# Cached K loads right behind the scores, V stores issued from ScalarE, one semaphore for each channel constant: a hybrid decoder layer on eight cores

## The chip, the cores and the metric
The kernel runs on all 8 cores of one Trainium2 chip. Each core computes 1024 of the 8192 prompt positions and 4 of the 32 sample sequences, and no core talks to another. The time is device microseconds of the slowest core.

## The reference
```python
def reference(...):                      # DEPTH = 1
    # D_MODEL 2048, 16 heads x 64, rotary; z = rms_norm(x) @ w_in (2048 x 7168)
    q, k, v, ga, u, vc, gb = _branch_inputs(xp, pos_p, norm_g[l], w_in[l], ln_g[l], ln_b[l])
    oa = _dilated_attention_prompt(q, k, v)        # windows (128,1), (512,4), (2048,16), merged
    oc = _chunk_mlp_prompt(u, vc, w_s[l], b_s[l])  # u * (masked 128x128 mix of layer_norm(gelu(vc)) + b_s)
    xp = _output(oa, ga, oc, gb, xp, w_out[l])     # x + [oa * silu(ga), oc * silu(gb)] @ w_out
    ...
    k_all = jnp.concatenate([cache_k[l], k], axis=1)   # samples: 2048 cached positions and 4 new ones
    v_all = jnp.concatenate([cache_v[l], v], axis=1)
    oa = _dilated_attention_sample(q, k_all, v_all, wb)
    ...
    return (rms_norm(xp, final_g), rms_norm(xs, final_g), k tail, v tail, k new, v new, vc new)
```

## The kernel before
Every engine runs its own program over one of two lists of events, so that the order of work is written out by hand. `ORDERP` covers the projections, `ORDERA` the attention and the gates; a last part multiplies with w_out. Everything between engines goes by semaphores.

**Projections** (to about 680 us). A core projects 24 blocks of 128 positions (16 blocks of halo, whose K and V the windows reach back to, and 8 own blocks) and one block of 16 sample rows. An `N` event is one tile on TensorE: 16 matmuls into one of two PSUM banks. An `E` event evacuates it. ScalarE does this, and then `nat_free` lets TensorE reuse the bank two tiles later. K tiles get rotary on VectorE and GpSimd. V tiles are copied to bf16 in `vbf` (two buffers) and stored to a scratch in HBM, `vscr`; for own blocks K and V tiles also go through the three buffers `of` to the outputs. ScalarE reuses `vbf` when `vscr_landed` tells that the store before the last has landed. SyncE issues those stores in the order of the tiles, together with the loads of x (`X` events) and of the rotary tables. At event `CI` SyncE waits until all stores have landed, because ln_g, ln_b and b_s are loaded into the space of these buffers; the three loads count on one semaphore, `chan_consts_in`, and all their readers wait for 48. VectorE scales by ln_g (L1019), GpSimd adds ln_b (L1230, L1234), and VectorE adds b_s to the mixed block three blocks later (`M` events). The scaled blocks go on to TensorE's mix.

**Attention** (about 685 to 1008 us). It runs over 160 units, 20 for each of 8 head pairs: `QK` (scores), exp on ScalarE, mask on VectorE, `PV`. The projections of the gates (`G`) fill TensorE between them. The samples are 32 items, two for each of 16 quarters (four sample sequences by four groups of two head pairs): `SQ` (scores against the cached K, L742) and `SP` (its PV). The cached K of a quarter comes through one transposed load (`load_cache_kt`, L1159, 512 KB) from a bf16 copy `kscr` into one of two buffers; the cached V (`load_cache_v`) comes from GpSimd. SyncE also loads V of the next head pair (`load_v`, L1272, L1274, L1277) when the fourth, twelfth and twentieth `PV` of a pair are done, each into the part of `Vt` that these have read. In `ORDERA` the event `CL` of a quarter stands behind the second `SP` of the quarter before, for both cached loads. SyncE's queue is in order: whatever waits in it holds what is behind.

Of the kernel before, what the change touches and what calls it, by code (L numbers as in the profile page):

```python
# [185 lines left out]
def order_a():  # L186
# [4 lines left out]
    for u in range(160):  # L191
# [8 lines left out]
        if ns < 32 and u >= 4 + 4.65 * ns and ns - np_ < 2:  # L200
            ev.append(('SQ', ns))
            su.append(u)
            ns += 1
        if made < len(late) and late[made][0] <= u:
            ev.append(('GY', late[made][1]))
            gyu[late[made][1]] = u
            made += 1
# [11 lines left out]
        if np_ < ns and u >= su[np_] + 3 and 2 <= gpos % 16 <= 13 and gyu.get(gpos // 16 + 2, u) < u:  # L219
            ev.append(('SP', np_, gpos // 16 + 3))  # L220
            np_ += 1
            if np_ % 2 == 0 and np_ // 2 + 1 < 16:
                ev.append(('CL', np_ // 2 + 1))
            if np_ == 32:
                ev.append(('WO', 8))
# [37 lines left out]
def build_program():  # L263
# [43 lines left out]
    with ExitStack() as es:  # L307
# [146 lines left out]
        s_xfree = sem("store_bufs_free")  # L454
        s_cin = sem("chan_consts_in")
        s_wm = sem("wm_in")
# [332 lines left out]
        def scalar_program(E):  # L789
            for ev in ORDERP:  # L790
# [25 lines left out]
                elif ev[0] == 'E':  # L816
# [12 lines left out]
                    elif p < 4:  # L829
                        if k in VSCR_OF:  # L830
                            v = VSCR_OF[k]
                            if v == 0:
                                E.wait_ge(s_v1, 2)
                            if v >= 2:
                                E.wait_ge(s_vs[v % 2], 16 * (v // 2))
                            E.activation(out=vbf[v % 2][:, :, 0:3:2, :], in_=nbank(k).rearrange("p (h e c) -> p h e c", h=4, e=2), func=AF.Copy).then_inc(s_vbf, 1)
                            if n < 16:
                                E.wait_ge(s_vbf, v + 1)
                        else:
                            E.activation(out=Vs[0:16, cc:cc + 512], in_=nbank(k)[0:16, :], func=AF.Copy).then_inc(s_vsd2, 1)  # L840
                        if k in OWN_OF:
                            o = OWN_OF[k]
                            if o >= 3:
                                E.wait_ge(s_of[o % 3], 16 * (o // 3))
                            E.activation(out=of[o % 3][0:nt, :], in_=nbank(k)[0:nt, :], func=AF.Copy).then_inc(s_vf, 1)
                            E.wait_ge(s_vf, OWNV.index(k) + 1)
                        E.sem_inc(s_natf, 1)
                    elif p < 6:
# [87 lines left out]
        def vector_program(E):  # L936
            E.wait_ge(s_gbc, 16)
            for ev in ORDERP:
# [72 lines left out]
                elif ev[0] == 'R':  # L1011
# [5 lines left out]
                    E.wait_ge(s_vrs, pos + 1)  # L1017
                    E.wait_ge(s_cin, 48)
                    E.scalar_tensor_tensor(out=vco[pos % 2][0:nt, :], in0=vcc[pos % 2][0:nt, :], scalar=sm[0:nt, c0 + 7:c0 + 8], in1=lng[0:nt, :],  # L1019
                                           op0=ALU.mult, op1=ALU.mult).then_inc(s_vco, 1)  # L1020
                elif ev[0] == 'M':
# [3 lines left out]
                    E.wait_ge(s_mix, pos + 1)  # L1025
                    if pos == 0:
                        E.wait_ge(s_kt, NKR)
                        E.wait_ge(s_rof, len(OWNK))
# [138 lines left out]
        def gpsimd_program(E):  # L1167
# [4 lines left out]
            for ev in ORDERP:  # L1172
# [51 lines left out]
                elif ev[0] == 'R':  # L1224
                    pos = ev[1]
                    b = (pos - 1) % 9
                    E.wait_ge(s_cin, 48)
                    E.wait_ge(s_vco, pos + 1)
# [7 lines left out]
            for ev in ORDERA:  # L1236
                if ev[0] == 'CL':
                    qi = ev[1]
# [40 lines left out]
        def sync_program(E):  # L1279
            E.dma_start(out=gbc, in_=norm_g.partition_broadcast(128)).then_inc(s_gbc, 16)  # L1280
            for ev in ORDERP:
# [9 lines left out]
                elif ev[0] == 'E':  # L1291
                    k = ev[1]
                    p, n, t0, nt = TILES[k]
                    cc = 512 * (p % 2)
                    if k in VSCR_OF:
                        v = VSCR_OF[k]
                        E.wait_ge(s_vbf, v + 1)
                        E.dma_start(out=vscr[n * 128:n * 128 + 128, (p % 2) * 768:(p % 2) * 768 + 768], in_=vbf[v % 2].rearrange("p h a c -> p (h a c)")).then_inc(s_vs[v % 2], 16)
                    if k in OWN_OF:
                        o = OWN_OF[k]  # L1300
                        if p < 2:
                            dst = k_own[t0:t0 + 128, cc:cc + 512] if n < 24 else k_samp[:, cc:cc + 512]
                            E.wait_ge(s_rof, OWNK.index(k) + 1)
                        else:
                            dst = v_own[t0:t0 + 128, cc:cc + 512] if n < 24 else v_samp[:, cc:cc + 512]
                            E.wait_ge(s_vf, OWNV.index(k) + 1)
                        E.dma_start(out=dst, in_=of[o % 3][0:nt, :]).then_inc(s_of[o % 3], 16)
                elif ev[0] == 'CI':
# [5 lines left out]
                    E.sem_inc(s_xfree, 1)  # L1314
                    E.dma_start(out=lng, in_=ln_g.partition_broadcast(128)).then_inc(s_cin, 16)
                    E.dma_start(out=lnb, in_=ln_b.partition_broadcast(128)).then_inc(s_cin, 16)
                    E.dma_start(out=bsb.rearrange("p g t -> p (g t)"), in_=b_s.partition_broadcast(128)).then_inc(s_cin, 16)
                    E.wait_ge(s_vsf, 1)
# [13 lines left out]
            for ev in ORDERA:  # L1332
                if ev[0] == 'PV' and ev[1] < 140 and ev[1] % 20 in (3, 11, 19):
                    E.wait_ge(s_pv, ev[1] + 1)
                    load_v(E, ev[1] // 20 + 1, ev[1] % 20 // 8)
                elif ev[0] == 'CL':
                    E.wait_ge(s_qk, SLOT_OF['SQ', 2 * ev[1] - 3] + 1)
# [155 lines left out]
```

## Time and profile before
| | us |
|---|---|
| median of 3 runs | 1150.39 |
| lowest and highest run | 1149.84, 1268.47 |
| profiled execution | 1147.87 |
| its span on the slowest core (4) | 1146.3 |
| spans of the eight cores | 1133.6 to 1146.3 |
| TensorE busy | 1006.5 (88%) |
| VectorE, ScalarE, GpSimd busy | 532.5, 453.4, 235.1 |

The profile is of one execution. A busy time is the sum of an engine's instructions; what an engine waited for stands in other views. The times inside the profile count from the first instruction of the core.

### The profile page before, as it was taken

How to read it: one execution, taken by the hardware profiler on the slowest of the kernel's cores; microseconds unless marked ns; L12 is line 12 of the kernel's file. 1: busy time of each engine (PE TensorE's matmuls, PEld its weight loads, DVE VectorE, ACT ScalarE, POOL GpSimd, SP SyncE). 2: the span in 40 equal slices, each digit the busy share in tenths (PEclk: the TensorE clock that was granted, in tenths of full speed). 3: DMA queues.
4: the chain of work that ended last, by engine and by line, in shares of the span. 5: the costliest groups of instructions: out<-in, count | busy, mean ns of one | idle time of the engine just before them, and what ended most of it. 6: DMA issues, size and time to landing. Idle time of an engine off the chain costs nothing.

```text
span 1146.3 us, 19473 instructions; the slowest of 8 cores (1133.6 to 1146.3 us)
## 1 busy us (share of the span) xinstructions
PE 1006.5 (88%) x6320; PEld 544.8 (48%) x6320; DVE 532.5 (46%) x909; ACT 453.4 (40%) x791; POOL 235.1 (21%) x248
## 2 busy tenths in 40 slices
PE   1679998999997899797999979699986988989996
PEld 1344444555443344343664446466664655634442
DVE  2565213556664360377216655436552553524333
ACT  2343223545444223444112235565663665621111
POOL 1133102222343470223104411121120111100000
PEclk9989999999998899999999979999997988999998
DMA  9986024566774369500974925999998899434431
GB/s 218 209 184 128 35 94 117 138 165 157 178 197 112 105 121 215 121 1 12 169 126 59 114 38 79 133 149 159 136 150 129 136 162 141 79 114 162 162 133 60
DMA packets 167841, 146.13 MB, mean 127 GB/s; under 512 B 88112, under 2 KB 150832, under 8 KB 162320
## 3 DMA queue, kind: packets, MB, share of 16 engines
q0 software_dynamic: 73936, 55.67, 36.4%
q1 hardware_dynamic: 93808, 89.21, 31.8%
q8 instruction: 55, 0.90, 0.3%
q14 instruction: 42, 0.34, 0.1%
HBM read 165.44 MB, written 34.93 MB: 175 GB/s over the span
## 4 chain that ended last, share of the span: by engine, by line
PE 66%; DMA 15%; DVE 7%; ACT 5%; issue 5%; POOL 1%; SPq 0%; DVEq 0%; ACTq 0%; POOLq 0%
PE ps L643 32%; PE ps L786 11%; DMA arena<-kscr 6%; PE ps L730 6%; DMA arena<-w_in 5%; PE ps L641 5%; PE ps L698 4%; PE ps L717 4%; DMA v_own<-arena 2%; PE ps L627 1%; PE ps L653 1%; ACT arena L884 1%; DMA arena<-b_s 1%; DVE arena L991 1%; DVE arena L1000 1%
## 5 line engine op out<-in xcount | busy, mean ns | idle before, releaser
L643 PE MATMUL ps<-arena 128*128 128x512 bf16 (+1 forms) x2176 | 497.5, 386 | 35.7 <-DMA arena<-w_in 10.4
L643 PEld LDWEIGHTS ps<-arena 128*128 128x128 bf16 (+1 forms) x2176 | 210.4, 99 | 287.3 <-issue 58.4
L1193 POOL TENSOR_TENSOR arena<-arena 128x512 f32<-128x512 f32 (+1 forms) x68 | 101.6, 1494 | 293.6 <-ACT arena L828 293.3
L730 PE MATMUL ps<-arena 128*128 128x352 bf16 (+1 forms) x720 | 142.8, 325 | 4.4 <-DVE arena L1123 3.6
L884 ACT ACTIVATE arena<-ps 128x512 bf16<-128x512 f32 x160 | 94.3, 593 | 102.6 <-PE ps L698 102.3
L786 PE MATMUL ps<-arena 128*128 128x512 bf16 (+1 forms) x576 | 126.3, 383 | 4.9 <-DVE arena L1127 4.9
L977 DVE TENSOR_TENSOR arena<-arena 128x256 f32<-128x256 f32 (+1 forms) x68 | 70.3, 1034 | 121.6 <-ACT arena L828 120.3
L1077 DVE TENSOR_TENSOR arena<-arena 128x512 bf16<-128x512 bf16 x160 | 67.5, 424 | 117.4 <-ACT arena L884 116.7
L698 PE MATMUL ps<-arena 128*128 128x128 bf16 (+2 forms) x296 | 102.2, 428 | 9.1 <-ACT arena L925 5.3
L815 ACT ACTIVATE arena<-ps 128x512 bf16<-128x512 bf16 (+1 forms) x68 | 39.0, 574 | 151.9 <-PE ps L653 151.5
L730 PEld LDWEIGHTS ps<-arena 128*128 128x128 bf16 x720 | 72.5, 104 | 55.2 <-issue 16.7
L717 PE MATMUL ps<-arena 128*128 128x128 bf16 (+2 forms) x736 | 86.5, 264 | 8.9 <-DVE arena L1077 3.1
L786 PEld LDWEIGHTS ps<-arena 128*128 128x128 bf16 (+1 forms) x576 | 56.1, 98 | 74.9 <-issue 7.9
L717 PEld LDWEIGHTS ps<-arena 128*128 128x128 bf16 x736 | 58.8, 113 | 28.7 <-issue 12.8
L1247 POOL CAST arena<-arena 64x4 bf16<-64x4 f32 x64 | 14.7, 229 | 268.4 <-DVE arena L1123 266.5
L828 ACT ACTIVATE arena<-ps 128x512 f32<-128x512 f32 (+1 forms) x68 | 40.2, 593 | 66.9 <-PE ps L643 61.8
L978 DVE TENSOR_TENSOR arena<-arena 128x256 f32<-128x256 f32 (+1 forms) x68 | 60.9, 895 | 0.0
L641 PE MATMUL ps<-arena 128*128 128x344 bf16 (+1 forms) x384 | 59.2, 317 | 1.8 <-ACT arena L856 1.8
L932 ACT ACTIVATE arena<-arena 128x2048 f32<-128x2048 f32 (+1 forms) x9 | 17.2, 1910 | 109.1 <-DVE arena L1138 109.1
L948 DVE SCALAR_TENSOR_TENSOR arena<-arena 128x2048 bf16<-128x2048 f32 (+1 forms) x25 | 59.0, 2360 | 2.6
L798 ACT ACTIVATE arena<-arena 128x2048 bf16<-128x2048 f32 (+1 forms) x25 | 47.7, 1908 | 26.7 <-DMA arena<-x_halo 13.2
L983 DVE TENSOR_TENSOR arena<-arena 128x512 bf16<-128x512 f32 (+1 forms) x68 | 49.2, 724 | 19.4 <-DVE arena L978 10.7
(111 smaller groups left out, 900.2 us busy)
## 6 DMA issues: line engine op xcount, KB each, us to landing
arena<-w_in POOLq DMA_DIRECT2D x10, 2048.0 KB, 23.9
arena<-x_halo SPq DMA_DIRECT2D x16, 1024.0 KB, 9.9
arena<-x_own SPq DMA_DIRECT2D x16, 1024.0 KB, 9.7
vscr<-arena SPq DMA_DIRECT2D x48, 192.0 KB, 6.5
kscr<-ck POOLq DMA_DIRECT2D x8, 1024.0 KB, 31.4
arena<-w_in POOLq DMA_DIRECT2D x8, 1024.0 KB, 16.6
arena<-cv POOLq DMA_DIRECT2D x32, 256.0 KB, 10.1
y_own<-arena SPq DMA_DIRECT2D x8, 1024.0 KB, 4.2
```

Source lines behind the costliest of these rows:

```text
L641: ins = E.matmul(out=nbank(k)[:, 0:nt], lhsT=W[:, j, b * 128:(b + 1) * 128], rhs=xnT[:, j, t0:t0 + nt], start=(j == 0), stop=(j == 15))
L643: ins = E.matmul(out=nbank(k)[0:nt, :], lhsT=xnT[:, j, t0:t0 + nt], rhs=W[:, j, :], start=(j == 0), stop=(j == 15))
L698: ins = E.matmul(out=ps_unit(u)[:, c:c + 2 * nq].rearrange("p (e q) -> p e q", e=2), lhsT=KT[:, hp, kt], rhs=QZ[hp % 2][:, :, qs], start=T ...
L717: ins = E.matmul(out=XY[:, e, oc], lhsT=Vt[:, vt, 64 * e:64 * e + 128], rhs=PTf[u % 3][:, pc], start=(u % 20 == 0 and n < 2), stop=False, ...
L730: ins = E.matmul(out=gbank(g), lhsT=WG[w % 3][:, j, cs:cs + 128], rhs=xnT[:, j, t0:t0 + nt], start=(j == 0), stop=(j == 15))
L786: ins = E.matmul(out=po[0:nt, q * 512:(q + 1) * 512], lhsT=lh, rhs=rh, start=(j == 8), stop=(j == 7))
L884: E.activation(out=PTf[u % 3], in_=ps_unit(u), func=AF.Exp, scale=SCALE).then_inc(s_exp, 1)
L948: E.scalar_tensor_tensor(out=xn[n % 2][0:nt, :], in0=xst[n % 2][0:nt, :], scalar=sm[0:nt, c0 + 3:c0 + 4], in1=gbc[0:nt, :], op0=ALU.mult, ...
L977: E.tensor_tensor(out=tm4[0:nt, :, 0, :], in0=rw4[0:nt, :, 1, :], in1=SN, op=ALU.mult).then_inc(s_rtmp, 1)
L978: E.tensor_tensor(out=tm4[0:nt, :, 1, :], in0=rw4[0:nt, :, 0, :], in1=SP, op=ALU.mult).then_inc(s_rtmp, 1)
L1077: E.tensor_tensor(out=PTf[u % 3], in0=PTf[u % 3], in1=unit_mask(u), op=ALU.mult).then_inc(s_pt, 1)
L1193: E.tensor_tensor(out=rt_.rearrange("p (h f) -> p h f", h=8)[0:nt], in0=raw_.rearrange("p (h f) -> p h f", h=8)[0:nt], in1=C, op=ALU.mult) ...
```

## The change
There are three edits.

1. The event `CL` is split. `CV`, the cached V of a quarter, stays where it was. `CK`, the cached K, stands right behind the `SQ` that reads the buffer for the last time. SyncE's wait for it (`qk_done`) is the same as before.
2. The stores of V, to `vscr` and to the outputs, are issued by ScalarE right behind the evacuation. ScalarE now waits for its own evacuation in every V tile before it issues the store; before, it did so in the halo blocks alone. K stores stay with SyncE.
3. ln_g, ln_b and b_s have a semaphore each, and each reader waits for its own constant.

```diff
@@ order_a
             ev.append(('SQ', ns))
             su.append(u)
             ns += 1
+            if ns % 2 == 0 and ns // 2 + 1 < 16:
+                ev.append(('CK', ns // 2 + 1))
...
             if np_ % 2 == 0 and np_ // 2 + 1 < 16:
-                ev.append(('CL', np_ // 2 + 1))
+                ev.append(('CV', np_ // 2 + 1))
@@ scalar_program, V tile
                             E.activation(out=vbf[v % 2][:, :, 0:3:2, :], in_=nbank(k).rearrange("p (h e c) -> p h e c", h=4, e=2), func=AF.Copy).then_inc(s_vbf, 1)
-                            if n < 16:
-                                E.wait_ge(s_vbf, v + 1)
+                            E.wait_ge(s_vbf, v + 1)
+                            E.dma_start(out=vscr[n * 128:n * 128 + 128, (p % 2) * 768:(p % 2) * 768 + 768], in_=vbf[v % 2].rearrange("p h a c -> p (h a c)")).then_inc(s_vs[v % 2], 16)
...
                             E.wait_ge(s_vf, OWNV.index(k) + 1)
+                            dst = v_own[t0:t0 + 128, cc:cc + 512] if n < 24 else v_samp[:, cc:cc + 512]
+                            E.dma_start(out=dst, in_=of[o % 3][0:nt, :]).then_inc(s_of[o % 3], 16)
@@ vector_program
-                    E.wait_ge(s_cin, 48)
+                    E.wait_ge(s_lng, 16)
...
                     if pos == 0:
+                        E.wait_ge(s_bsb, 16)
@@ gpsimd_program
-                    E.wait_ge(s_cin, 48)
+                    E.wait_ge(s_lnb, 16)
@@ sync_program, event CI
-                    E.dma_start(out=lng, in_=ln_g.partition_broadcast(128)).then_inc(s_cin, 16)
-                    E.dma_start(out=lnb, in_=ln_b.partition_broadcast(128)).then_inc(s_cin, 16)
-                    E.dma_start(out=bsb.rearrange("p g t -> p (g t)"), in_=b_s.partition_broadcast(128)).then_inc(s_cin, 16)
+                    E.dma_start(out=lng, in_=ln_g.partition_broadcast(128)).then_inc(s_lng, 16)
+                    E.dma_start(out=lnb, in_=ln_b.partition_broadcast(128)).then_inc(s_lnb, 16)
+                    E.dma_start(out=bsb.rearrange("p g t -> p (g t)"), in_=b_s.partition_broadcast(128)).then_inc(s_bsb, 16)
```

SyncE in the attention stage, before: from the last part of V for head pair 4 to that for head pair 5. `DMA_TRANSPOSE` is a cached K load (of quarters 10 and 11), the others are V loads.

```order
L1277 DMA arena<-vscr 128x4x192 [waits pv_done]
L1277 DMA arena<-vscr 128x4x192 x2
L1272 DMA arena<-vscr 128x16x192 [waits pv_done]
L1159 DMA_TRANSPOSE arena<-kscr 128x2x1024 [waits qk_done]
L1274 DMA arena<-vscr 128x9x192 [waits pv_done]
L1159 DMA_TRANSPOSE arena<-kscr 128x2x1024 [waits qk_done]
```

The same place after the change, where the lines are seven higher (L1166 is L1159):

```order
L1284 DMA arena<-vscr 128x4x192 [waits pv_done]
L1284 DMA arena<-vscr 128x4x192 x2
L1166 DMA_TRANSPOSE arena<-kscr 128x2x1024 [waits qk_done]
L1279 DMA arena<-vscr 128x16x192 [waits pv_done]
L1166 DMA_TRANSPOSE arena<-kscr 128x2x1024 [waits qk_done]
L1281 DMA arena<-vscr 128x9x192 [waits pv_done]
```

Each of the two K loads has moved ahead of one V load. So have those of quarters 2, 3, 8 and 12 to 15; those of quarters 4 to 7 and 9 stand where they stood.

ScalarE in the last run of V tiles of own blocks, before: L836 evacuates to `vbf`, L845 to `of`.

```order
L836 ACTIVATE arena<-ps 128x4x2x64 [waits nat_full,vscr_landed1]
L845 ACTIVATE arena<-ps 128x512 [waits own_out_landed0]
L836 ACTIVATE arena<-ps 128x4x2x64 [waits vf_done,nat_full,vscr_landed0]
L845 ACTIVATE arena<-ps 128x512 [waits own_out_landed1]
L836 ACTIVATE arena<-ps 128x4x2x64 [waits vf_done,nat_full,vscr_landed1]
```

After, where L840 and L849 are these two evacuations:

```order
L840 ACTIVATE arena<-ps 128x4x2x64 [waits nat_full,vscr_landed1]
L842 DMA vscr<-arena 128x768 [waits vbf_done]
L849 ACTIVATE arena<-ps 128x512 [waits own_out_landed0]
L852 DMA v_own<-arena 128x512 [waits vf_done]
L840 ACTIVATE arena<-ps 128x4x2x64 [waits nat_full,vscr_landed0]
L842 DMA vscr<-arena 128x768 [waits vbf_done]
```

Two issues have come in for each tile, the first of them between the two evacuations, with a wait for the first.

## Rows read from the trace of the kernel before
**Rows 1.** The page: the chain by engine, and the DMA engines' busy tenths in 40 slices
```profile
DMA  9986024566774369500974925999998899434431
...
PE 66%; DMA 15%; DVE 7%; ACT 5%; issue 5%; POOL 1%; SPq 0%; DVEq 0%; ACTq 0%; POOLq 0%
```
**Rows 2.** The view of the cores: span and mean granted clock
```profile
core 3: 1143.7 us, clock 0.941
core 4: 1146.3 us, clock 0.957
```
**Rows 3.** Waits, core 4 (first) and core 3: us in total, times, longest
```profile
PE ps L742 <- DMA arena<-kscr: 22.2, 3, 9.8
...
PE ps L742 <- DMA arena<-kscr: 14.3, 2, 10.6
...
DVE arena L1019 <- DMA arena<-b_s: 1.1, 1, 1.1
```
**Rows 4.** Timeline of TensorE, core 4: start, us, what, idle before it
```profile
711.76 0.36 PE L742 MATMUL ps<-arena 128*128 128x8 bf16 x8
...
744.52 0.35 PE L742 MATMUL ps<-arena 128*128 128x8 bf16 x8 [8.05 <-DMA arena<-kscr]
...
840.84 0.34 PE L742 MATMUL ps<-arena 128*128 128x8 bf16 x8
...
873.13 0.33 PE L742 MATMUL ps<-arena 128*128 128x8 bf16 x7 [9.84 <-DMA arena<-kscr]
...
969.52 0.33 PE L742 MATMUL ps<-arena 128*128 128x8 bf16 x7 [4.28 <-DMA arena<-kscr]
```
**Rows 5.** The chain in order of time, core 4: issue, us to landing
```profile
720.76 23.41 DMA arena<-kscr
...
846.07 26.72 DMA arena<-kscr
...
944.95 24.22 DMA arena<-kscr
```
**Rows 6.** Windows, core 4 (first) and core 3: busy us, then PEclk, DMA share, GB/s
```profile
740.00:750.00 10.00, 5.48 (x40) 3.63 (x41) 1.27 (x5) 0.88 (x3) 1.70 (x4) 0.50 1.30 147
...
871.00:881.00 10.00, 4.36 (x32) 2.81 (x33) 0.85 (x4) 0.74 (x2) 0.28 (x2) 0.50 0.93 147
```
**Rows 7.** Timelines of SyncE and TensorE near quarter 10, DMA issues with landing, core 4
```profile
845.46 0.52 SPq L1272 DMA_DIRECT2D arena<-vscr  x1
846.07 23.11 SPq L1159 DMA_TRANSPOSE arena<-kscr  x1
...
887.46 0.61 PE L717 MATMUL ps<-arena 128*128 128x64 bf16 x8 [0.47 <-DVE arena L1077]
...
arena<-vscr SPq DMA_DIRECT2D x8, 768.0 KB, 17.4
```
**Rows 8.** The channel constants, core 4: timelines, DMA issues with landing, the chain
```profile
463.05 0.34 SPq L1315 DMA_DIRECT2D arena<-ln_g  x1
...
474.94 1.27 DVE L1019 SCALAR_TENSOR_TENSOR arena<-arena 16x1024 f32<-16x1024 f32 x1 [7.36 <-DMA arena<-b_s]
...
arena<-ln_g SPq DMA_DIRECT2D x1, 512.0 KB, 7.5
...
463.97 10.86 DMA arena<-b_s
```
**Rows 9.** Issues held (ns, min/median/max), a wait, ScalarE's timeline; core 4, projections
```profile
L1298 SPq DMA_DIRECT2D vscr<-arena x48: 319/326/385, 105.8 to 452.8; - x48
...
L1179 POOL DMA_DIRECT2D arena<-w_in x10: 1142/1206/1255, 3.3 to 571.0; - x10
...
ACT arena L836 <- PE ps L643: 37.7, 14, 2.9
...
349.19 1.91 ACT L798 ACTIVATE arena<-arena 128x2048 bf16<-128x2048 f32 x1 [7.83 <-DMA arena<-x_own]
...
449.63 0.60 ACT L836 ACTIVATE arena<-ps 128x512 bf16<-128x512 f32 x1 [3.55 <-DMA vscr<-arena]
```

More of the change, by code:

```diff
@@ L454, in build_program @@
         s_xfree = sem("store_bufs_free")
-        s_cin = sem("chan_consts_in")
+        s_lng = sem("ln_g_in")
+        s_lnb = sem("ln_b_in")
+        s_bsb = sem("b_s_in")
         s_wm = sem("wm_in")
@@ L1236, in gpsimd_program @@
             for ev in ORDERA:
-                if ev[0] == 'CL':
+                if ev[0] == 'CV':
                     qi = ev[1]
@@ L1294, in sync_program @@
                     cc = 512 * (p % 2)
[L1295 to L1299, printed above, removed]
-                        o = OWN_OF[k]
[L1301 to L1306, printed above, removed]
+                    if k in OWN_OF and p < 2:
+                        o = OWN_OF[k]
+                        dst = k_own[t0:t0 + 128, cc:cc + 512] if n < 24 else k_samp[:, cc:cc + 512]
+                        E.wait_ge(s_rof, OWNK.index(k) + 1)
                         E.dma_start(out=dst, in_=of[o % 3][0:nt, :]).then_inc(s_of[o % 3], 16)
@@ L1335, in sync_program @@
                     load_v(E, ev[1] // 20 + 1, ev[1] % 20 // 8)
-                elif ev[0] == 'CL':
+                elif ev[0] == 'CK':
                     E.wait_ge(s_qk, SLOT_OF['SQ', 2 * ev[1] - 3] + 1)
```

## Prediction
> **What bounds the kernel now.** I read the page's chain first: TensorE holds 66% of it and transfers 15% [rows 1]. So work on TensorE sets the time, and the 15% is where it stood and waited for data. The view of the cores says which core to argue about: core 4 is the slowest by 2.6 us only, core 3 is next, and the two gain unequally [rows 2]. The waits name the largest wait of TensorE for a transfer inside the attention stage: on core 4 22.2 us in three waits for the transposed loads of cached K, on core 3 14.3 us in two [rows 3]. The timeline of TensorE places those of core 4: 8.05 us before the scores of quarter 3, 9.84 before quarter 10, 4.28 before quarter 15 [rows 4]. Behind such a wait the granted clock stands at half for some microseconds [rows 6]. Outside this stage I read the start of the LayerNorm chain [rows 8] and ScalarE in the K/V projections [rows 9], since the other two edits are there.
>
> **Cached K, issued right behind the scores.** The chain gives issue and time under way: quarter 3 issued at 720.76 and 23.4 us under way, quarter 10 at 846.07 and 26.7, quarter 15 at 944.95 and 24.2 [rows 5]. The buffers of the first two were free when the last scores of quarters 1 and 8 ended, at 712.1 and 841.2 [rows 4]; they were issued 8.6 and 4.9 us later, because SyncE stood at a V load whose own wait, for PV, ended later. The third I take to have a like head start, so that its 4.28 us are covered. The change puts nine of the fourteen later K loads ahead of such a V load; the five others keep their place. A head start can be priced in two ways.
> (a) The landing moves by the head start and no more. Then core 4 gets back 8.05 + 4.9 + 4.28 = 17.2 us.
> (b) The K load also leaves behind it the V load that was queued directly ahead. For quarter 10 that one was issued at 845.46, 0.6 us before, with 768 KB, and such loads land 17.4 us after their issue in the median [rows 7]. Then all 22.2 us go. I take (b): that the transposed load held SyncE's queue for 23.11 us [rows 7] says that it got in behind something.
> In sentences of its own: the Trainium skill, DMA: Bandwidth & Descriptors, section "Queues, rings and completion order", says that an engine consumes the descriptors of one ring in order. By it the V bytes queued ahead have to go first, and the K load gains more than its head start: 22.2 us and not 17.2.
>
> Half clock: from 740 to 750 TensorE was busy for 5.48 us at half rate, which costs 2.7 us; taken alike for the two other waits, 8 on core 4. On core 3 the long wait costs 4.36/2 = 2.2 us, and I add 1.7 for the short one as an estimate from the same rows [rows 6].
>
> What comes in return: loads that were spread over the waits lie closer together, and the DMA engines were busy for nine tenths or more in seven of the nine slices from 716 to 974 us [rows 1]. Loads that keep their place may become late. I charge 1 us per core, from 0 to 5.
> Core 4: -22.2 - 8 + 1 = -29. Core 3: -14.3 - 3.9 + 1 = -17. By (a) core 3's long wait shrinks by 4.9 us only and keeps its clock, while the short one (14.3 - 10.6 = 3.7) goes with its 1.7: -9 with the charge.
>
> The V loads that are now behind a K load are covered: the one issued at 845.46 was needed by PV at 887.46 [rows 7]. Behind a K load that starts at 841.2 and holds the queue 23.1 us it is issued at 864.3; the need moves forward with the removed wait to 877.6, so 13.3 us stay for a landing of 17.4 in the median. Once the K load is first it should hold the queue for less. Cost 0, at most 4 us; uncovered, every further microsecond is one of TensorE's.
>
> **One semaphore for each constant.** VectorE's first scaling waited 7.36 us, until b_s had landed, at 463.97 + 10.86 = 474.8; ln_g was issued at 463.05 and landed 7.5 us later, at 470.6 [rows 8]. The scaling needs ln_g alone, so it starts 4.2 us earlier. GpSimd's addition needs ln_b, issued between the two. The LayerNorm chain behind it goes from VectorE through ScalarE's bank evacuations to TensorE, so I let the 4 us through on core 4. b_s is first read three blocks later, so the new wait for it costs nothing. On core 3 the same wait is 1.1 us [rows 3]: there TensorE is behind, not the constants. I count 1.
>
> **V stores from ScalarE.** 48 stores to the scratch and 18 to the outputs leave SyncE and become 66 issues in ScalarE's stream. No row shows an issue on ScalarE. Nearest rows: the same stores hold SyncE 0.33 us each, GpSimd's weight loads hold it 1.2 us each [rows 9]. I take 0.33, because the transfer is the same one. In the halo blocks (32 stores) ScalarE waits for TensorE before an evacuation (14 such waits, 37.7 us, so 2.7 each), which hides them. In the own blocks each V tile gets two issues and one more wait between its two evacuations, some 0.8 us in all, and ScalarE is on the edge there: at 449.63 it evacuates 3.55 us late, held by a scratch store that had not landed [rows 9]. Queued behind it is the release of the PSUM bank, and TensorE waits for that two tiles later. TensorE needs some 3.5 us for a tile and ScalarE then some 2, so the loss is met once for a run of V tiles and not for each: +1.5 us, bounds 0 and 6. Against it: the load of x for which ScalarE waited 7.83 us [rows 9] stood in SyncE's queue behind two V stores. It still stands behind the K stores, which wait for GpSimd, so it gains 1 to 3 us. Net 0, from -4 to +6.
> By itself: the same page of the Trainium skill, section "Issuing engines are not separate DMA queues", says that issuing from several engines saves only the sequencer's time, as all transfers run on the same 16 engines. By it the stores land no earlier, and of the x load's gain 1 us is left; the net would be +0.5.
>
> **The sum.** Core 4: 1146.3 - 29 - 4 = 1113. Core 3: 1143.7 - 17 - 1 = 1126, and it becomes the slowest. The execution took 1.6 us more than its span (1147.87) and stands 2.5 us under the median of the runs (1150.39). 1126 + 1.6 + 2.5 = 1130; another microsecond for a core in between gives 1131, 1.7% faster. By (a) core 3 ends at 1143.7 - 9.3 - 1 = 1133, which makes 1137 or 1138.
>
> **Rivals.**
> 1. Transfers as a whole are the bound of the attention stage (0.2). For it: the row of nines, and landings of 23 to 27 us. Against: short of nine in two of nine slices, and before and behind the stage the engines stand half idle [rows 1], room that earlier issues can use. Then a wait that is removed comes back before another quarter, core 3 keeps all but 1 or 2 us, and the time is 1146. The skill's sentence on the shared 16 engines points this way.
> 2. Nothing comes back and the projections gain (0.2): no charge in the attention stage (-1), the x load 3 us earlier (-3), no further core in between (-1), so 1126. If all 7.83 us of that wait went (-5) and the timed runs lay as low as the profiled one (-2.5), 1119.
> 3. Slower: an issue on ScalarE costs as on GpSimd, 1.2 us (0.05). In the own blocks 34 issues x 1.2 = 41 us stand in the path ScalarE, PSUM bank, TensorE; if all of it counts, 1131 + 41 = 1172. It decides from 0.6 us an issue, where 34 x 0.6 = 20 eats the gain. Against it: 0.33 us in the median of 48 stores on SyncE.
> 4. V loads late behind K loads (0.05): 4 us each at quarters 10 and 15, so 1139.
>
> **Chances.** Forecast 0.5 (1131, own range 1124 to 1139). A measurement of this kernel tells about 2% from no change, and that border is at 1127.4. Faster by over 2%: rival 2 and a quarter of the forecast, 0.32. Slower by over 2%: 0.04, most of rival 3. Within: 0.64. The range goes from rival 2's 1119 to rival 1's 1146.
>
> **What would show it.** Right: TensorE's waits for K loads fall from 22.2 us to under 5, the scores of quarters 3, 10 and 15 start without a gap, VectorE's scaling waits about 3 us, for ln_g, and ScalarE's issues take 0.3 to 0.4 us. Wrong: waits of the same sum before quarters 6, 9 or 12 (rival 1), PV waiting for its V (rival 4), issues near 1 us with gaps of TensorE in the own blocks (rival 3). The forecast also fails if another core than 3 is last, or if the halo blocks, costed at nothing, show gaps of TensorE.

## The result and the profile after

| | before | after |
|---|---|---|
| median | 1150.33 us (4 runs) | 1135.84 us (4 runs, 1134.54 to 1137.61) |
| ratio, 95% interval | | 0.9898, 0.9858 to 0.9939 |
| profiled execution | 1147.87 us | 1136.83 us |
| slowest core in it | 4, 1146.3 us | 1, 1135.3 us |

Now and then an execution is some per cent slower on the cores of one die or of both, whatever the kernel, so ratios, mean spans and the medians of the experiments leave them out, here and below (of before, the run at 1268.47 us). The change makes the kernel 1.0% faster. The interval leaves out no change at all, but the gain is less than the 2% from which a difference counts here. The forecast was 1131 us, 1.7% faster.

The page, as in [rows 1]: transfers have fallen from 15% to 11% of the chain, and the row of nines in the attention stage is still there.

```profile
DMA  9997123557574449900790942999799999434431
...
PE 67%; DMA 11%; DVE 7%; issue 7%; ACT 6%; POOL 1%; ACTq 1%; DVEq 0%; POOLq 0%; SPq 0%
```

The view of the cores, as in [rows 2]. Core 3 is not the last, as forecast; core 1 is, and in the other three runs core 7 and twice core 0 were.

```profile
core 1: 1135.3 us, clock 0.962
...
core 3: 1128.7 us, clock 0.962
core 4: 1128.1 us, clock 0.966
```

The waits of TensorE for cached K (now L746), core 4 first, then core 1 (us in total, times, longest), beside [rows 3]:

```profile
PE ps L746 <- DMA arena<-kscr: 6.9, 1, 6.9
...
PE ps L746 <- DMA arena<-kscr: 8.7, 1, 8.7
```

The timeline of TensorE on core 4 at quarters 3, 10 and 15, as in [rows 4]:

```profile
738.32 0.34 PE L746 MATMUL ps<-arena 128*128 128x8 bf16 x8
...
863.32 0.35 PE L746 MATMUL ps<-arena 128*128 128x8 bf16 x8 [6.85 <-DMA arena<-kscr]
...
953.20 0.34 PE L746 MATMUL ps<-arena 128*128 128x8 bf16 x8
```

Quarters 3 and 15 start without a gap in this trace. Quarter 10 still waits, on all eight cores, for 1.7 to 8.7 us (before 5.7 to 10.6). The chain (issue, us to landing) beside [rows 5] shows why, first for core 4 and then for core 1:

```profile
833.84 29.13 DMA arena<-kscr
...
837.41 30.37 DMA arena<-kscr
```

The buffer is free at 833.2 on core 4 and the load is issued 0.6 us later, and then it is under way for 29 us, longer than the 26.7 of before. The longer landing has eaten part of the head start.

How that goes at the three quarters is seen best in the mean of the eight cores (us; a load lands "after free" that long after the last scores that read its buffer):

| quarter | before: issued after free | landed after free | wait of TensorE | changed: issued after free | landed after free | wait |
|---|---|---|---|---|---|---|
| 3 | 8.8 | 30.8 | 7.0 | 0.1 | 13.3 | 0 |
| 10 | 4.9 | 30.0 | 7.9 | 0.5 | 26.5 | 4.4 |
| 15 | 7.7 | 26.2 | 1.3 | 0.1 | 22.4 | 0 |

Only at quarter 3 did the load gain more than its head start. At quarters 10 and 15 it gained less (3.5 and 3.8 us), as it was under way longer than before. On core 4 the landings of quarters 3 and 15 took 17.7 and 19.2 us, against 23.41 and 24.22 in [rows 5]:

```profile
arena<-kscr SPq DMA_TRANSPOSE x1, 17.7
...
arena<-kscr SPq DMA_TRANSPOSE x1, 19.2
```

The channel constants, as in [rows 8]: the scaling (now L1025) waits 1.84 us, for ln_g, where it waited 7.36 us for b_s.

```profile
476.44 1.27 DVE L1025 SCALAR_TENSOR_TENSOR arena<-arena 16x1024 f32<-16x1024 f32 x1 [1.84 <-DMA arena<-ln_g]
```

ScalarE's issues, core 4 (ns, min/median/max), and its timeline at the load of x, beside [rows 9]. An issue holds ScalarE for a third of a microsecond, like SyncE, and the wait for x is 1.84 us where it was 7.83.

```profile
L842 ACTq DMA_DIRECT2D vscr<-arena x48: 326/326/351, 105.2 to 459.7; - x48
L852 ACTq DMA_DIRECT2D v_own<-arena x16: 338/344/1289, 315.6 to 460.8; - x16
...
346.32 1.91 ACT L802 ACTIVATE arena<-arena 128x2048 bf16<-128x2048 f32 x1 [1.84 <-DMA arena<-x_own]
```

Still, the K/V stage became no shorter. In its place there is a wait that the kernel before did not have. The timelines of GpSimd and TensorE on core 4:

```profile
330.10 1.11 POOL L1170 DMA_DIRECT2D kscr<-ck  x1
...
366.12 1.11 POOL L1172 DMA_DIRECT2D kscr<-ck  x1 [17.50 <-issue]
367.25 1.27 POOL L1200 TENSOR_TENSOR arena<-arena 128x512 f32<-128x512 f32 x1
...
369.80 0.58 PE L657 MATMUL ps<-arena 128*128 128x128 bf16 x4 [5.85 <-DVE arena L989]
```

L1170 and L1172 are the copies of the cached K to `kscr`, eight in all (`PC` events). GpSimd comes to the last one, stands for 17.5 us (14 to 17.5 on the eight cores) although the program has no wait on a semaphore there, and issues it at 366.1, 0.4 us after the copy before has landed (issued 330.1, landed 365.7). Only then does it add up a rotated K tile, for which VectorE and TensorE stand. The windows of TensorE show the trade (busy us of 20, then the granted clock), first the kernel with the V stores left on SyncE (run e4 below), then the changed one; core 4, 340 to 360 and 360 to 380 us:

```profile
340.00:360.00 20.00, 13.28 (x73) 0.83 0.58 172
360.00:380.00 20.00, 19.94 (x110) 1.00 0.44 110
```

```profile
340.00:360.00 20.00, 19.32 (x119) 1.00 0.55 158
360.00:380.00 20.00, 13.15 (x54) 0.74 0.37 85
```

Six microseconds were won in the first window and nearly seven lost in the second. In e4 GpSimd stood at the same copy, but TensorE was late itself, for the load of x (ScalarE, TensorE and GpSimd of e4, core 4):

```profile
350.06 1.91 ACT L802 ACTIVATE arena<-arena 128x2048 bf16<-128x2048 f32 x1 [7.62 <-DMA arena<-x_own]
...
356.60 1.01 PE L647 MATMUL ps<-arena 128*128 128x512 bf16 x2 [6.72 <-ACTq L851]
...
363.87 1.11 POOL L1170 DMA_DIRECT2D kscr<-ck  x1 [16.16 <-issue]
```

### The profile page after: what moved, and what is told of

Same layout as the page of the kernel before. It is cut to its first block, busy times and chain, and to the rows that moved or that the text cites. A ratio compares the mean times of both kernels' runs of the same rounds, so it can differ in the third digit from the quotient of the medians.

```text
span 1135.3 us, 19424 instructions; the slowest of 8 cores (1117.3 to 1135.3 us)
## 1 busy us (share of the span) xinstructions
PE 1005.1 (89%) x6320; PEld 542.5 (48%) x6320; DVE 529.8 (47%) x909; ACT 453.5 (40%) x791; POOL 235.1 (21%) x248
## 4 chain that ended last, share of the span: by engine, by line
PE 67%; DMA 11%; DVE 7%; issue 7%; ACT 6%; POOL 1%; ACTq 1%; DVEq 0%; POOLq 0%; SPq 0%
PE ps L647 31%; PE ps L790 11%; PE ps L734 6%; PE ps L702 5%; DMA arena<-w_in 5%; PE ps L645 5%; PE ps L721 4%; DMA arena<-kscr 3%; DMA vscr<-arena 2%; PE ps L631 1%; ACT arena L890 1%; PE ps L657 1%; DMA v_own<-arena 1%; DVE arena L997 1%; DVE arena L1013 1%
## 5 line engine op out<-in xcount | busy, mean ns | idle before, releaser
L647 PE MATMUL ps<-arena 128*128 128x512 bf16 (+1 forms) x2176 | 499.8, 387 | 32.9 <-DMA arena<-w_in 10.2
L734 PE MATMUL ps<-arena 128*128 128x352 bf16 (+1 forms) x720 | 140.4, 321 | 5.2 <-DVE arena L1130 4.2
L983 DVE TENSOR_TENSOR arena<-arena 128x256 f32<-128x256 f32 (+1 forms) x68 | 68.3, 1005 | 122.7 <-ACT arena L832 121.3
L989 DVE TENSOR_TENSOR arena<-arena 128x512 bf16<-128x512 f32 (+1 forms) x68 | 52.0, 765 | 27.7 <-POOL arena L1200 16.6
L631 PE MATMUL ps<-arena 128*128 128x128 bf16 (+1 forms) x400 | 28.3, 228 | 33.7 <-DVE arena L954 33.6
L984 DVE TENSOR_TENSOR arena<-arena 128x256 f32<-128x256 f32 (+1 forms) x68 | 58.1, 854 | 0.0
```

Of the source, the lines that this page charges most:

```text
L647: ins = E.matmul(out=nbank(k)[0:nt, :], lhsT=xnT[:, j, t0:t0 + nt], rhs=W[:, j, :], start=(j == 0), stop=(j == 15))
L734: ins = E.matmul(out=gbank(g), lhsT=WG[w % 3][:, j, cs:cs + 128], rhs=xnT[:, j, t0:t0 + nt], start=(j == 0), stop=(j == 15))
L983: E.tensor_tensor(out=tm4[0:nt, :, 0, :], in0=rw4[0:nt, :, 1, :], in1=SN, op=ALU.mult).then_inc(s_rtmp, 1)
L984: E.tensor_tensor(out=tm4[0:nt, :, 1, :], in0=rw4[0:nt, :, 0, :], in1=SP, op=ALU.mult).then_inc(s_rtmp, 1)
```

## Experiments

Cores differ by 10 us and more in one execution, and the slowest is a different one from run to run. So the table gives three means over the eight cores of the trace (the first gelu of the LayerNorm blocks, which ends the K/V stage; the first QK; the attention stage from there to the first product with w_out), the mean span of the cores over the timed runs (standard error 0.5 to 1.3 us), their median time, and the ratio to the kernel before, measured beside it. In the row of before, span and median are those measured beside e1 to e4, the three stage times those of its first trace. All rows but the first two are experiments; "K", "V", "S" are the three edits in the order of the change.

| kernel | gelu | first QK | attention | mean span | median | ratio (95%) |
|---|---|---|---|---|---|---|
| before | 461.8 | 677.3 | 325.2 | 1136.5 | 1148.1 | |
| changed (K, V, S) | 466.5 | 677.1 | 311.1 | 1125.0 | 1135.8 | 0.9898 (0.9858 to 0.9939) |
| e1 K | 458.6 | 674.0 | 310.7 | 1122.3 | 1132.5 | 0.9864 (0.9804 to 0.9925) |
| e2 V | 463.9 | 678.2 | 324.6 | 1139.4 | 1150.3 | 1.0016 (0.9992 to 1.0040) |
| e3 S | 457.9 | 669.5 | 322.0 | 1130.7 | 1140.9 | 0.9935 (0.9908 to 0.9962) |
| e4 K, S | 459.7 | 670.7 | 313.0 | 1119.6 | 1130.9 | 0.9841 (0.9788 to 0.9895) |
| e5 K, V, S, copy in LayerNorm | 455.8 | 676.1 | 312.6 | 1123.8 | 1136.1 | 0.9869 (0.9840 to 0.9899) |
| e6 K, S, copy in LayerNorm | 457.2 | 679.4 | 312.5 | 1130.7 | 1141.9 | 0.9921 (0.9890 to 0.9952) |
| e7 K, V late, S | 466.8 | 676.9 | 315.6 | 1126.5 | 1138.5 | 0.9899 (0.9860 to 0.9939) |
| e8 K, S, w_out later | 460.2 | 671.4 | 308.9 | 1118.9 | 1133.8 | 0.9866 (0.9823 to 0.9909) |
| e9 K, V, S, copy at 600 | 455.9 | 666.0 | 311.0 | 1116.0 | 1125.1 | 0.9802 (0.9765 to 0.9838) |
| e10 K, S, copy at 600 | 459.8 | 670.1 | 315.2 | 1119.7 | 1130.5 | 0.9836 (0.9800 to 0.9872) |
| e11 as e9, w_out later | 456.2 | 667.2 | 308.2 | 1114.8 | 1128.0 | 0.9826 (0.9775 to 0.9877) |
| e12 as e9, w_out last | 459.7 | 669.9 | 309.7 | 1117.7 | 1132.3 | 0.9837 (0.9797 to 0.9876) |

Before had a mean span of 1136.5, 1136.8 and 1136.7 us beside e1 to e4, e5 to e8 and e9 to e11, and of 1142.6 beside e12: that one is to be read by its ratio. Among kernels with the K edit and the w_out loads in their place the attention stage reads 310.7 to 315.6, so one trace settles no 2 us of it. The first QK of before, 677.3, comes from a trace in which cores 2 and 3 were 6 to 9 us later than the mean of the others; e1, with the same code up to there, has 674.0. As the kernel before itself moved by up to 6 us from one series to another, mean spans are compared safely within a series only: changed; e1 to e4; e5 to e8; e9 to e11; e12.

**e1 to e4: each edit by itself.** The K edit alone, the V edit alone, the constants alone, and K with the constants (the changed kernel less V). The core of each:

```diff
 # e1
+            if ns % 2 == 0 and ns // 2 + 1 < 16:
+                ev.append(('CK', ns // 2 + 1))
 # e2
+                            E.wait_ge(s_vbf, v + 1)
+                            E.dma_start(out=vscr[...], in_=vbf[v % 2]...).then_inc(s_vs[v % 2], 16)
 # e3
-                    E.wait_ge(s_cin, 48)
+                    E.wait_ge(s_lng, 16)
 # e4: e1 and e3
```

> The kernel before with the first edit alone: each cached K load stands right behind the scores that free its buffer; V stores stay with SyncE, one semaphore for the three constants. Theory 1 (the waits for cached K were waits for the issue order, and only quarter 10 is held by other transfers too): the attention stage, from the first QK to the first of the last products, falls by 13 to 15 us in the mean of the eight cores, as it fell from 325.2 to 311.1 us with all three edits; quarters 3 and 15 start without a gap, quarter 10 keeps 2 to 9 us; the projections stay at the 677 us of before; time 1136 to 1138 us. Theory 2 (the gain in the attention stage needs the other edits, through the times at which the cores arrive there): it falls by less than 10 us.

> The kernel before with the second edit alone: the V stores, to the scratch and to the outputs, issued by ScalarE. Theory 1 (the second issue and the wait between the two evacuations hold the release of the PSUM bank, and the edit lengthens the K/V projections): the first gelu of the LayerNorm blocks comes 4 to 7 us later than before (456 to 461 us on the undisturbed cores), the projections end about 4 us later than 677 us in the mean, time 1153 to 1156 us. Rival (the later gelu of the changed kernel came from the state of that one execution, from clocks and transfers): first gelu within 2 us of before, time 1150 +- 1.5 us. Attention stage as before, 325 us, by both.

> The kernel before with the third edit alone: a semaphore for each of ln_g, ln_b and b_s. Theory 1 (the constants gain what was predicted, and in the changed kernel the V stores took it back): the stretch from the first gelu to the first scaling falls from about 15 to about 11 us, the projections end 3 to 4 us earlier than 677 us in the mean, time 1146 to 1148 us. Rival (the gain is lost again inside the LayerNorm chain, where TensorE is behind anyway): the projections end at 677 +- 1 us, time 1149 to 1151 us.

> Edits one and three together, without the V stores on ScalarE: the changed kernel with only the second edit undone. Theory 1: both gains stand and nothing takes the constants' 3 to 4 us back: projections 673 to 674 us in the mean, attention stage 311 us, time 1131 to 1133 us, so 3 to 5 us under the changed kernel. Rival: as the changed kernel, 1135 to 1137 us.

K alone takes 14.5 us off the attention stage and 14.2 off the mean span: theory 1 holds in size, and the other edits have no part in it. One of its signs did not hold: core 5 waited at quarter 15.

V alone puts 5.3 us on the K/V stage (463.9 against 458.6 in e1, same code there but for V) and 2.9 on the mean span (standard error 0.9). Its time, 1150.3 us, is the one that the rival named, and its ratio shows no difference; that it costs something is read from the mean span and the stage alone.

The constants alone bring the first QK from 674.0 to 669.5 and the mean span down by 5.8 us. K and S together come out as expected (1130.9 us), and faster than all three edits: the mean span is 5.4 us shorter, but across two series, and the intervals of the ratios overlap (0.9788 to 0.9895, 0.9858 to 0.9939). So the change seems to hold one edit that cost about 5 us; e5 to e10 bear on it.

The times of e1 and e3 lie 4 to 6 and 5 to 7 us under what was expected; 2 us of that is a lower time of the kernel before, measured beside them.

Quarter 15 is not mended by the K edit. Its mean wait was 1.3 us before and is 0 to 2.1 us in the kernels that have the edit, here on core 2 of e4:

```profile
952.58 0.35 PE L746 MATMUL ps<-arena 128*128 128x8 bf16 x8 [11.05 <-DMA arena<-kscr]
```

That the changed kernel shows no wait there is the luck of one trace. What delays this load stays open.

**e5, e6: the copy that holds GpSimd.** The eighth copy is taken out of the K/V stage, in the changed kernel and in e4.

```diff
-            ev.append(('PC', (k - FIRST_MID) // 6))
+            if (k - FIRST_MID) // 6 < 7:
+                ev.append(('PC', (k - FIRST_MID) // 6))
+        if k == LAST_OF_P[4]:
+            ev.append(('PC', 7))
```

> The changed kernel, and the last of the eight copies of the cache that GpSimd issues (kscr from the cached K, the one for which it waited until the copy before had landed) moved from the own blocks of the K/V stage to the middle of the LayerNorm stage. Theory 3 (the earlier load of x did gain its 5 us, at 355 us, and they were lost at once at 370 us, where TensorE waits for a rotated K tile that GpSimd can add only when it is done with that issue): the gap of 5 to 6 us at 370 us is gone, the first gelu comes 4 to 6 us earlier than in the changed kernel (466.5 us in the mean of the cores), the mean span of the cores falls from 1125 to 1120 us, time 1130 to 1132 us. Rival (the loss of the V stores lies in the hold of the bank release alone): gelu within 1.5 us of 466.5, time 1135 to 1137 us.

> The same move of the last copy of the cache in the kernel with edits one and three and V stores left on SyncE. Theory 3: no gain, as there TensorE waits in that place for the load of x that stands behind the V stores (7 us at 356 us), and GpSimd's issue is over by then: first gelu 459 to 461 us in the mean as without the move, mean span 1119 to 1121 us, time 1129 to 1133 us. Rival (the copies slow the K/V stage as transfers, wherever the stores are issued): first gelu 3 us or more earlier, time 1127 us.

In e5 the gap at 370 us is gone and the gelu comes 10.7 us earlier, more than the 4 to 6 expected. In e6 it comes 2.5 us earlier, and there, as expected, the wait for x stays at 340 to 360 us. So the held copy is the main cause of the V edit's loss in the K/V stage. It is not all of it: of the 6.8 us by which the gelu of the changed kernel is later than that of e4, 1.1 are there ahead of the first V store and so are not the edit's, and 1.5 come in the halo blocks (see e7). But neither kernel got faster, since I had put the copy in a bad place. TensorE on core 4 in e5:

```profile
564.07 1.04 PE L648 MATMUL ps<-arena 128*128 128x352 bf16 x3 [6.94 <-DMA arena<-w_in]
```

The copy was issued at 517.2, ahead of the next weight pieces, and one of those landed late: all eight cores of e5 wait there for 4.4 to 9.3 us, and none of the changed kernel or of e9. From the gelu to the first QK e5 needs 9.7 us more than the changed kernel, and e6 11.2 us more than e4, and e6 is slower than e4 by 11 us in time and mean span (across two series).

**e7: the hold of the PSUM bank.** ScalarE does both evacuations, gives the bank free, and issues the stores after that.

```diff
+                        if k in VSCR_OF:
+                            E.wait_ge(s_vbf, v + 1)
                         E.sem_inc(s_natf, 1)
+                        if k in VSCR_OF:
+                            E.dma_start(out=vscr[...], ...).then_inc(s_vs[v % 2], 16)
```

> The changed kernel with ScalarE's V stores issued behind the release of the PSUM bank, that is behind both evacuations and the increment, instead of between them. Theory 2 (the hold of the release by an issue of 0.33 us and a wait costs time in the blocks from the 17th V tile on and again in the own blocks): the V tiles 17 to 34 lose 0 instead of 1.5 us against the kernel without V stores on ScalarE, the first gelu comes 2 to 3 us earlier than the 466.5 us of the changed kernel, mean span 1122 to 1123 us, time 1132 to 1134 us. Rival (only GpSimd's hold by the copy at 370 us counts): gelu at 466 +- 1 us, time 1135 to 1137 us.

Gelu at 466.8 against 466.5: nothing is gained, and the V tiles 17 to 34, where ScalarE's evacuations drift 1.5 us behind those of e4, drift in e7 as well. My theory 2 falls: issuing behind the release gains nothing in sum. Where those 1.5 us come from stays open; they are there in e2 too, against e1.

**e8: what holds cached K at quarter 10.** In e4, the w_out loads after head pair 3 go ten units later.

```diff
-        if h >= 1 and i == 4:
+        if h >= 1 and i == (14 if h == 4 else 4):
             ev.append(('WO', h - 1))
```

> The kernel with edits one and three; the loads of w_out (1.5 MB) that follow head pair 3 are issued by GpSimd ten units later, behind the cached V of quarter 11 instead of ahead of the cached K of quarter 10 on the shared transfer engines. Theory 1 (that wait, the last one left for cached K, is set by the burst of GpSimd's loads and not by SyncE's order): the cached K of quarter 10 lands 20 to 24 us after its buffer is free instead of 27 to 30, its gap falls from a mean near 4 us to under 1, and no wait of more than 1 us comes up at quarter 11 or 12: attention stage 309 to 310 us instead of 311 to 313, mean span 2 to 4 us less, time 1128 to 1131 us. Rival (the gate weights and V, which stay, set the landing): landing and gap within 1 us of before, same time.

The cached K of quarter 10 lands 13.5 to 17.8 us after its buffer is free, in the mean 15.7, where e4 has 25.5, and its gap is 0 on all eight cores. TensorE at the scores of quarter 10 on core 4, e4 and then e8:

```profile
855.51 0.35 PE L746 MATMUL ps<-arena 128*128 128x8 bf16 x8 [4.95 <-DMA arena<-kscr]
```

```profile
850.74 0.34 PE L746 MATMUL ps<-arena 128*128 128x8 bf16 x8
```

So it was w_out (1 MB as the profile counts it, one load of 512 KB and two of 256; the 1.5 MB of the expectations here and of e12 was my slip), on GpSimd's queue and on the same transfer engines, and not SyncE's order. The mean span, however, is only 0.7 us better, inside its error, and the time is no better: core 5 of that trace waited 6.0 us for V at 883 us and core 6 5.3 us at 874 us, and no core of e4 waited for V near there.

**e9, e10, e11: the copy in a better place, and both moves.** The eighth copy now stands behind the first rotated Q tile, near 600 us, where the weights have landed; in the changed kernel, in e4, and in the changed kernel with the w_out move of e8.

```diff
+        if k == LAST_OF_P[7] + 2:
+            ev.append(('PC', 7))
```

> The changed kernel with the last copy of the cache moved once more: no longer into the LayerNorm stage, where it stood ahead of two weight pieces on the transfer engines and TensorE then waited 6.9 us for one of them, but behind the first rotated Q tile (about 600 us), when the last weights have landed. Theory 3 (the V stores from ScalarE lose in the K/V stage only by meeting the held GpSimd): first gelu at 456 us in the mean as with the first move (changed kernel 466.5), no wait for a weight piece near 564 us, first QK at 666 to 668 us instead of 677, mean span of the cores 1114 to 1117 us instead of 1125, time 1125 to 1128 us. Rival (the gain in the K/V stage is given back behind it in any case, since other weights or V loads set the end of the projections): first QK at 674 us or later, time 1133 us or more.

> The same second move in the kernel with edits one and three, V stores on SyncE. Theory 3: there the copy costs the K/V stage 2 to 3 us only (first gelu 457 us against 460), so first QK at 668 to 669 us instead of 670.7, mean span 1117 to 1118 us, and V stores on ScalarE then are worth 1 to 2 us where they cost 5 before: the kernel above is faster than this one by 1 to 2 us in the mean span. Rival (the V stores cost time by themselves, through the length of ScalarE's path): this one has the smaller mean span, by 2 us or more.

> All three edits, the last copy of the cache behind the first rotated Q tile, and the loads of w_out of head pair 3 ten units later. If both further moves add up: mean span 1111 to 1115 us, time 1122 to 1126 us, faster than the kernel before by over 2%. Rival: as without the later w_out loads (the gap of quarter 10 comes back elsewhere), within 1 us of the mean span of that kernel.

e9 came out as expected: gelu 455.9, first QK 666.0, mean span 1116.0, 1125.1 us. GpSimd and TensorE in it, core 4: the issue is not held, and the second window stays full at full clock.

```profile
600.17 1.15 POOL L1175 DMA_DIRECT2D kscr<-ck  x1
```

```profile
340.00:360.00 20.00, 17.26 (x97) 0.91 0.62 184
360.00:380.00 20.00, 19.89 (x105) 1.00 0.28 93
```

e10 did not gain the 2 to 3 us that I had given it: its gelu is at 459.8, as in e4, and the 457.2 of e6 was no effect of the copy or a small one. With the copy away the V edit is worth 3.7 us in the mean span (1116.0 against 1119.7, one series, standard error of the difference 1.2), where with the copy in place it costs 2.9 (e2, one series) or 5.4 (changed against e4, two series). The sign of one edit hangs on where another engine's transfer is issued. e9 is 2.0% faster than the kernel before, with an interval of 1.6 to 2.4%, so whether it is faster by over 2% is unclear; its interval lies wholly under that of the changed kernel.

The mean span of e11 is 1.2 us under that of e9, inside the errors, and its time is 3 us longer, so the w_out move adds nothing that these runs can show. In e11 the gap of quarter 10 is again 0 everywhere, and six of eight cores run the attention stage in 303 to 310 us. The other two, cores 2 and 7, need 314 and 315. TensorE of core 7:

```profile
871.04 0.59 PE L724 MATMUL ps<-arena 128*128 128x64 bf16 x8 [8.22 <-DMA arena<-vscr]
```

The same loads on core 7 and then on core 0 of this run, 835 to 875 us (KB each, median us to landing):

```profile
arena<-w_out POOLq DMA_DIRECT2D x2, 512.0 KB, 17.1
arena<-vscr SPq DMA_DIRECT2D x1, 768.0 KB, 7.5
arena<-vscr SPq DMA_DIRECT2D x3, 192.0 KB, 14.0
```

```profile
arena<-w_out POOLq DMA_DIRECT2D x2, 512.0 KB, 7.2
...
arena<-vscr SPq DMA_DIRECT2D x1, 768.0 KB, 7.4
arena<-vscr SPq DMA_DIRECT2D x3, 192.0 KB, 3.5
```

On one core two of the three groups need two to four times as long as on another that runs the same program in the same stretch of it; the load of 768 KB needs as long on both. The time counts the slowest.

**e12: the w_out loads at the end.** They go behind the last cached K load, into the last head pair.

```diff
+        if h == 7 and i == 6:
+            ev.append(('WO', 3))
```

> As the run before with all edits and both moves, but the w_out loads of head pair 3 (1.5 MB) go to the last head pair (near 950 us, where the transfer engines are idle half of the time), and not ten units later, where on two of eight cores V for the next pair landed late and TensorE waited 7 to 8 us for it near 871 us. If those waits were the burst given back in another place (the rival of the prediction that transfers as a whole bound the attention stage): no wait for cached K of quarter 10 and none over 3 us for V near 871 us on any core, attention stage 303 to 306 us on all cores but those that wait at quarter 15, mean span of the cores 1110 to 1113 us, time 1121 to 1124 us. If they have nothing to do with those loads: V waits of 5 to 8 us on two cores again, mean span 1114 to 1116 us, time 1125 to 1130 us.

Half of it came true. No core waits at quarter 10, and none for V near 871 us, so those waits had most likely been the w_out burst in another place (two of eight cores in e8 and in e11, none in e12, one trace each). Six cores run the attention stage in 305 to 310 us. But cores 4 and 6 need 317 and 320. Core 6 waited in three places from 934 to 953 us, for V and for cached K, and core 4 here:

```profile
740.37 31.27 DMA arena<-kscr
...
771.99 0.35 PE L751 MATMUL ps<-arena 128*128 128x8 bf16 x8 [9.02 <-DMA arena<-kscr]
```

This is quarter 5, whose load lands 7.5 us after the free buffer in the mean of e4; it was issued over 80 us ahead of anything that the move touches. Against before, measured beside it, the mean span is 2.2% shorter (1117.7 to 1142.6; e9 1.8%), but the time gained nothing (0.9837 against 0.9802, the intervals overlap). What makes a core's transfers slow for one burst, and why it is another core in each run, these runs don't tell; that cores share something outside their own engines would fit, but it is not shown.

## Why the prediction was right, and where it was wrong

Time and range held (1135.84 us in 1119 to 1146, and within 2%), but the sum behind them did not. Core 4 was to end at 1113 us and ended at 1128.1, its terms for cached K and for the V stores too favourable by some 9 and 5 us. The time came near only since the forecast stood on core 3 and the range was 27 us wide. That core ended 2.4 us above its 1126, and by luck: its attention stage gave 10.2 us and not 16 or 17, and its first QK came 4.5 us earlier (684.2 to 679.7) where 1 was forecast, in part because it had been late in the trace of before. Of the signs set down as right, two held (the scaling waits for ln_g, an issue on ScalarE takes a third of a microsecond) and two did not: core 4 still waits 6.9 us for cached K, not under 5, and quarter 10 has a gap. Of the signs of failure, two came: another core than 3 is last, and the halo blocks lose time.

- **Cached K.** Mechanism right in part: SyncE's order was the whole wait at quarter 3 and a part of it at quarter 10, and one edit alone gives what was gained there (e1). Size: 14 to 14.5 us in the mean of the cores; on core 4 the attention stage fell by 20.1 us (333.1 to 313.0), where the sum had -29, and on core 3 by 10.2 (321.4 to 311.2), where it had -17. Of the 20.1 us the waits are 15.3 (22.2 to 6.9), which leaves 4.8 for the clock and the rest, where the sum had 8 less 1. The step that failed is the choice of price (b), "Then all 22.2 us go". It held at quarter 3 alone, where the landing after the free buffer fell from 30.8 to 13.3 us in the mean, by twice the head start of 8.8. The Trainium skill's rule of one ring in order (DMA: Bandwidth & Descriptors, Queues, rings and completion order) was one ground of (b), and the trace agrees with what I drew from it only there. At quarter 15 the landing fell from 26.2 to 22.4 us and at quarter 10 from 30.0 to 26.5, less than by the head start; the sum by (a), 1137 or 1138 us, would have come nearer. At quarter 10 the load was not behind SyncE's V bytes but beside GpSimd's w_out (e8: 15.7 us without them). I had seen the row of nines and the 4.9 us of head start and did not ask what else was in flight.
- **Constants.** Right: -4 us on core 4 stood in the sum, and e3 measures -4.5 us at the first QK in the mean of the cores (-5.8 in the mean span). The 1 us for core 3 came from a trace in which cores 2 and 3 were late.
- **V stores.** The issue was sized rightly (0.33 us; rows 0.33 and 0.34), the net was not: "Net 0, from -4 to +6", measured +2.9 us alone and about +5.4 beside the other edits, near the end of those bounds. ScalarE's wait for x fell by 6 us (7.83 to 1.84) and not by "1 to 3". What I left out was the next late thing behind it: GpSimd, held by the copy until 366 us, which TensorE did not meet before only because it stood for x at that time. For cached K I had asked where a removed stall goes and what is late next; here I had not.
- **Halo blocks** were costed at nothing and lose about 1.5 us in the mean (the evacuations of V tiles 17 to 32); the cause is open.
- **Slowest core.** I named core 3 from one trace. Cores 1, 7, 0 and 0 were last in the four runs of the changed kernel. What stayed was the distance in the mean: the slowest core is 8 to 10 us above the mean of the eight in those four runs, and 4 to 16 us, 10 in the mean, in the fifty runs of before that stand beside the experiments.
- **Rival 1** (transfers as a whole bound the stage) got 0.2 and has a part of the truth. The gap at quarter 10 went from 7.9 to 4.4 us in the mean and no further, quarter 15 kept its wait in most kernels with the edit, and e8, e11 and e12 each took a wait away and met another on one or two cores. The sentence of the Trainium skill that DMAs run on the same 16 engines whatever engine started them (DMA: Bandwidth & Descriptors, Issuing engines are not separate DMA queues) pointed this way, and e8's 25.5 to 15.7 us agrees with it. Rivals 3 and 4 did not happen: no issue near 1.2 us in the median, no wait for V in the changed kernel.

## What to carry to other kernels

When an edit takes a stall away, look on every other engine for what was ready only just before the stall ended; here a held issue on GpSimd had been hidden by a wait of TensorE, and it turned a gain of some 4 us into a loss. A load can be late through what stands ahead of it in its own queue and through what other queues have in flight: at quarter 3 an earlier issue was enough, at quarter 10 only fewer bytes beside the load helped. Test the edits of a change one by one, and in pairs where one may uncover the other: the V edit cost 3 to 5 us with the copy in place and gained 3.7 without.

## What the runs showed of the hardware

- GpSimd stood 14 to 18 us at an issue of a 512-row copy without waiting on a semaphore, and issued 0.4 us after the copy before had landed, in e4 and in the changed kernel, on every core; it stood so in the kernel before, too. Issued at 517 or 600 us, where no other copy was under way, the same instruction took 1.1 us. An unfinished copy alone is not the condition, though: on core 4 of the changed kernel each of the copies two to seven was issued 2 to 5 us before the one ahead of it had landed, and none was held. What the condition is stays open.
- A transposed load of 512 KB held SyncE for 1.3 to 21 us in the changed kernel and up to 24 us in the kernel before, and the loads behind it in SyncE's queue were issued that much later. In the changed kernel the 384 stores of V to the scratch (48 on each of eight cores) held ScalarE for 0.33 to 0.35 us each; of the 128 stores of V blocks to the outputs four took over 1.3 us, at most 3.0.
- In e11, between 835 and 875 us of each core's own time, three loads of V of 192 KB were under way 3.5 us in the median on one core and 14.0 on another, while one of 768 KB took 7.4 and 7.5 us.
